# Weight chunks of a decoder layer loaded two at a time: one transfer of 2 MB instead of two of 1 MB

## The chip, the cores and the metric

The kernel runs on all eight cores of one Trainium2 chip. Each core has a TensorE (PE), a VectorE (DVE), a ScalarE (ACT), a GpSimd (POOL) and a SyncE (SP), which here issues the DMA transfers, and 16 DMA engines that carry them. The metric is the device time of the slowest core in microseconds (us); lower is better. All eight cores run the same program on different rows and do not talk to each other.

## The reference

One decoder layer on x of shape (1, 256, 1024) in float32. Cut to what matters:

```python
q, k, v, xr, gr = split(x @ w_in)                     # w_in: 1024 x 2560, five parts of 512 columns
attn = causal_attention_with_alibi(q, k, v)           # 8 heads of 64; one block of 256 keys
lru  = rg_lru(causal_conv4(xr)) * gelu(gr)            # gated linear recurrence over positions
x1   = layer_norm(2**0.25 * x + concat(attn, lru) @ w_out)       # w_out: 1024 x 1024
h    = square(relu(x1 @ w_up + b_up))                            # w_up: 1024 x 4096
out  = layer_norm(2**0.25 * x1 + h @ w_down + b_down)            # w_down: 4096 x 1024
```

## The kernel before

Each core computes 32 of the 256 output rows. It repeats what needs all positions (keys, values, the recurrence) and reads all the weights: 46 chunks of 128 partitions x 2048 floats, 1 MB each, 8 KB in each partition. Chunks 0 and 1 are for the recurrence input, 2 and 3 for keys, 4 to 9 for queries, values and gates, 10 to 13 are `w_out`, 14 to 29 `w_up`, 30 to 45 `w_down`. In memory each chunk is one unbroken block.

The chunks go through a ring in the on-chip memory. Chunk n lives in slot n % 17. SP issues all loads in program order (lines 184 to 200), and before it loads chunk n it waits until chunk n - 17 has been used (`used`); the engines count uses on semaphores such as `up_used` and `down_used`. Each slot has a semaphore of its own (`slot_in`), and `arrived(n)` is the wait on it. The bias and norm rows share the memory of slots 15 and 16, so chunk 15 also waits for `spread_ok`.

The order on each engine is the order in the text. In the last stage PE runs `down(f)` for f = 0 to 31 (line 417). Two values of f use one chunk: f = 24, 25 use chunk 42, f = 26, 27 chunk 43, f = 28, 29 chunk 44, f = 30, 31 chunk 45. Each f is four matmuls of 32 output rows and 256 columns; the trace shows each of them as two records, so x8 is one f and x16 one chunk. PE waits for a chunk where its first f begins. Chunk 45 comes in four pieces (`last_in`), and PE waits for each piece as it needs it.

After some f PE also runs transposes of the identity whose result nobody reads (`keep_busy`, line 437). The table sets how many after which f:

```python
WARM = {23: 3, 24: 3, 25: 3, 26: 3, 27: 6, 29: 3}
```

They stand in PE's queue like other work. Behind `down(31)` come a chain of small steps for the second layer norm on DVE, PE and ACT (lines 680 to 697) and the store of the output.

Of the kernel before, what the change touches and what calls it, by code (L numbers as in the profile page):

```python
# [23 lines left out]
P = 128  # L24
SEQ = 256
D = 1024
# [6 lines left out]
OWN = SEQ // CORES  # L33
FIRST_OWN = SEQ - OWN
G = P // OWN
KT = D // P
JT = LRU_W // P
QW = D // G
UB = FF // (G * 512)
LAST = [(0, QW // 2), (QW // 2, QW * 3 // 4), (QW * 3 // 4, QW)]  # L40
CHUNK = 2048
RING = 17
BLK = 64
WARM = {23: 3, 24: 3, 25: 3, 26: 3, 27: 6, 29: 3}
ALPHA = 2.0 ** 0.25
# [5 lines left out]
XR0, K0, Q0, V0, GR0, OUT0, UP0, DN0 = 0, 2, 4, 6, 8, 10, 14, 30  # L51
N_CHUNKS = 46
# [10 lines left out]
def hybrid_layer(nc, xt_d, w_in_d, w_out_d, w_up_d, w_dn_d, gate_d, par_d, rows_d, out_d):  # L63
    with ExitStack() as ctx:
        def sb(name, shape):
            return ctx.enter_context(nc.sbuf_tensor(name, shape, F32))

        def sem(name):
            return ctx.enter_context(nc.semaphore(name))


        ring = sb("ring", [P, RING, CHUNK])
        xt = sb("xt", [P, KT, SEQ])
        xq = sb("xq", [P, QW])
        par = sb("par", [P, N_PAR])

        rows = ring[0:G, RING - 2:, :].rearrange("p r c -> p (r c)")[:, 0:N_ROWS]
        ident = sb("ident", [P, P])
# [3 lines left out]
        beyond = sb("beyond", [P, 2, SEQ])  # L82
        spread = sb("spread", [P, N_ROWS])
        gate_w = sb("gate_w", [P, 2, JT, P])
# [7 lines left out]
        vs = sb("vs", [P, SEQ // P, ATT_W])  # L92
        q_rows = sb("q_rows", [P, P])
        qt = sb("qt", [P, HEADS, OWN])
        g_rows = sb("g_rows", [P, P])
        prob = sb("prob", [P, 2, SEQ])

        gate_c = prob[:, :, :].rearrange("p a (j c) -> p a j c", j=JT)
        prob_t = sb("prob_t", [P, 2, 2, P])
        neg_max, sums, r_sums = sb("neg_max", [P, 2]), sb("sums", [P, 2]), sb("r_sums", [P, 2])  # L100
        cat = sb("cat", [P, KT, OWN])

        z, scaled = (kt[:, 2 * n:2 * n + 2, :] for n in range(2))
        row_sum, neg_local, mean, off, off_sq, sq_sum, dev, r_dev = (
            sb(n, [P, 2]) for n in ("row_sum", "neg_local", "mean", "off", "off_sq", "sq_sum", "dev", "r_dev"))
        base_sum, base_mean, neg_var = (sb(n, [P, 1]) for n in ("base_sum", "base_mean", "neg_var"))
        part_stats, quarter, quarter_w = sb("part_stats", [P, 6]), sb("quarter", [P, 2]), sb("quarter_w", [P, P])
        whole = sb("whole", [P, 2])
        eps, warm = sb("eps", [P, 1]), sb("warm", [P, 1])

        x1, res2, squares, x1_t = (root[:, n * QW:(n + 1) * QW] for n in range(4))
        x1_t = x1_t.rearrange("p (b c) -> p b c", b=2)

        h_in, h_rows = (t[:, :].rearrange("p (u c) -> p u c", u=UB) for t in (gate_r, gate_i))
        h_t = decay[:, :].rearrange("p (u b c) -> p u b c", u=UB, b=4)
        y = sb("y", [P, QW])
        bank = [ctx.enter_context(nc.psum_tensor(f"bank{n}", [P, 512], F32)) for n in range(8)]


        slot_in = [sem(f"slot_in{n}") for n in range(RING)]  # L120
        last_in = [sem(f"last_in{n}") for n in range(1 + len(LAST))]
        xt_in = sem("xt_in")
        par_in, rows_in, gate_in, out_done = sem("par_in"), sem("rows_in"), sem("gate_in"), sem("out_done")
        zeros_ok, zero_gate_ok, gate_w_ok = sem("zeros_ok"), sem("zero_gate_ok"), sem("gate_w_ok")
        spread_w_ok, ident_ok, mean_w_ok, away_ok, warm_ok = sem("spread_w_ok"), sem("ident_ok"), sem("mean_w_ok"), sem("away_ok"), sem("warm_ok")
        mask_ok, xq_ok, xq_out = sem("mask_ok"), sem("xq_ok"), sem("xq_out")
# [26 lines left out]
        def slot(n):  # L153
            return ring[:, n % RING, :]

        def arrived(n):

            return slot_in[n % RING], 16 * (n // RING + 1)

        def used(n):  # L160

            if n < K0:
                return xr_ok, 2 * (n - XR0 + 1)
            if n < Q0:
                return k_ok, 2 * (n - K0 + 1)
            if n < V0:
                return q_ok, 1
            if n < GR0:
                return v_ok, 2
            if n < OUT0:  # L170
                return gr_ok, 1
            if n < UP0:
                return mix_used, n - OUT0 + 1
            if n < DN0:
                return up_used, n - UP0 + 1
            return down_used, n - DN0 + 1
# [4 lines left out]
        @block.sync  # L181
        def _(sy):

            sy.dma_start(slot(0), w_in_d[0]).then_inc(slot_in[0], 16)
            sy.dma_start(xt[:, :, :], xt_d).then_inc(xt_in, 16)
            sy.dma_start(rows, rows_d).then_inc(rows_in, 16)
            sy.dma_start(par[:, :], par_d).then_inc(par_in, 16)
            for n in range(1, N_CHUNKS):
                src = (w_in_d[n] if n < OUT0 else w_out_d[n - OUT0] if n < UP0 else w_up_d[n - UP0] if n < DN0
                       else w_dn_d[n - DN0])  # L190
                if n == RING - 2:
                    sy.wait_ge(spread_ok, N_ROWS // 512)
                if n >= RING:
                    sy.wait_ge(*used(n - RING))
                if n == N_CHUNKS - 1:

                    for h, c in enumerate([slice(0, D)] + [slice(D + G * a, D + G * b) for a, b in LAST]):
                        sy.dma_start(slot(n)[:, c], src[:, c]).then_inc(last_in[h], 16)
                else:
                    sy.dma_start(slot(n), src).then_inc(slot_in[n % RING], 16)  # L200
                if n == 1:
                    sy.dma_start(gate_c, gate_d).then_inc(gate_in, 16)
            sy.wait_ge(y_ok, 1)
            sy.dma_start(out_d, y[:, :]).then_inc(out_done, 16)
            sy.wait_ge(out_done, 16)


        @block.gpsimd
        def _(pool):
            GP = nc.gpsimd  # L210

            GP.memset(spread_w[:, :], 1.0).then_inc(spread_w_ok, 1)
            pool.wait_ge(spread_w_ok, 1)
            GP.affine_select(out=spread_w[:, :], in_=spread_w[:, :], compare_op=ALU.is_ge, fill=0.0, base=0,
                             pattern=[[1, P]], channel_multiplier=-OWN).then_inc(spread_w_ok, 1)
            pool.wait_ge(spread_w_ok, 2)
            GP.affine_select(out=spread_w[:, :], in_=spread_w[:, :], compare_op=ALU.is_ge, fill=0.0, base=OWN - 1,
                             pattern=[[-1, P]], channel_multiplier=OWN).then_inc(spread_w_ok, 1)
            GP.memset(xrp[:, :, 0:TAPS - 1], 0.0).then_inc(zeros_ok, 1)
            GP.memset(qt[:, :, :], 0.0).then_inc(zeros_ok, 1)  # L220
            GP.memset(eps[:, :], LN_EPS).then_inc(zeros_ok, 1)
            GP.memset(ident[:, :], 0.0).then_inc(ident_ok, 1)
            pool.wait_ge(ident_ok, 1)
            GP.affine_select(out=ident[:, :], in_=ident[:, :], compare_op=ALU.not_equal, fill=1.0, base=0,
                             pattern=[[-1, P]], channel_multiplier=1).then_inc(ident_ok, 1)

            GP.iota(mask[:, :], [[1, SEQ]], base=-FIRST_OWN, channel_multiplier=-1,
                    allow_small_or_imprecise_dtypes=True).then_inc(away_ok, 1)

            GP.memset(gate_w[:, :, :, :], 0.0).then_inc(zero_gate_ok, 1)  # L230
            pool.wait_ge(zero_gate_ok, 1)
            pool.wait_ge(gate_in, 16)
            for h in range(2):
                r = slice(h * BLK, (h + 1) * BLK)
                if h == 1:
                    pool.wait_ge(gate_w_ok, 1)
                GP.tensor_copy(gate_w[r, :, :, r], gate_c[r]).then_inc(gate_w_ok, 1)
            pool.wait_ge(gate_w_ok, 2)
            GP.memset(mean_w[:, :], 0.0).then_inc(mean_w_ok, 1)
            for n in range(G):  # L240
                pool.wait_ge(mean_w_ok, n + 1)
                GP.affine_select(out=mean_w[:, :], in_=mean_w[:, :], compare_op=ALU.not_equal, fill=1.0 / D,
                                 base=-OWN * n, pattern=[[0, G], [-1, OWN]], channel_multiplier=1).then_inc(mean_w_ok, 1)
            pool.wait_ge(mean_w_ok, G + 1)
            GP.tensor_scalar(quarter_w[:, :], mean_w[:, :], float(QW), None, ALU.mult).then_inc(quarter_w_ok, 1)


        @block.tensor
        def _(pe):
# [13 lines left out]
            for j in range(JT):  # L263
                pe.wait_ge(*arrived(XR0 + j // 2))
                if j == 2:
                    pe.wait_ge(spread_w_ok, 3)
                    pe.wait_ge(rows_in, 16)
                    spread_rows(0)
                if j >= 2:
                    pe.wait_ge(xr_out, j - 1)  # L270
                channels(XR0 + j // 2, j, bank[j % 2][:, 0:SEQ], xr_ok)

            def keys(j):
                pe.wait_ge(*arrived(K0 + j // 2))
                if j >= 2:
                    pe.wait_ge(k_out, j - 1)
                channels(K0 + j // 2, j, bank[2 + j % 2][:, 0:SEQ], k_ok)
# [489 lines left out]
```

## Time and profile before

| | |
|---|---|
| median of the runs | 164.27 us (164.07 to 164.48) |
| profiled execution, its own time | 165.11 us |
| its span, slowest core (core 0) | 163.4 us |
| spans of cores 1 to 7 | 159.7, 161.0, 161.7, 161.1, 162.0, 159.9, 160.2 us |
| PE busy on core 0 | 123.4 us, 76% |
| bytes read from HBM by one core | 49.6 MB, 304 GB/s over the span |

The span goes from the first to the last instruction of a core; the device time of an execution is 1.7 us longer here, for what lies around it. Times in the rows are microseconds from the start of the span. DMA share is the mean busy share of the 16 DMA engines, PEclk the granted clock of TensorE as a part of 2.4 GHz. An issue of a DMA and its landing are different things: the first is SP's instruction, the second the moment when all 16 engines have written their part and PE's wait is over.

### The profile page before, as it was taken

The page shows a single profiled execution, that of the slowest core. Times are in us where ns is not written, and L with a number is a line of the kernel's source. Part 1 is how long each engine was busy: PE and PEld are TensorE (multiplying, and loading weights), DVE is VectorE, ACT ScalarE, POOL GpSimd, SP SyncE. Part 2 cuts the span into 40 slices and gives each one's busy share as a digit, 9 for nine tenths or more (in the row PEclk, how much of TensorE's full clock was granted, in tenths as well). Part 3 has the DMA queues.
Part 4 walks back from the last instruction along what each step waited for, and adds up shares of the span by engine and source line. Part 5 has one row for each costly group of instructions (what it writes and reads, how often), then busy time and mean ns, then how long its engine had stood idle before and what let it go on. Part 6 is the DMA issues. An engine that isn't in the chain of part 4 may idle for free.

```text
span 163.4 us, 2081 instructions; the slowest of 8 cores (159.7 to 163.4 us)
## 1 busy us (share of the span) xinstructions
PE 123.4 (76%) x897; PEld 65.3 (40%) x897; DVE 32.2 (20%) x89; ACT 29.6 (18%) x56; POOL 6.1 (4%) x22
## 2 busy tenths in 40 slices
PE   0029999999999899999489993558744855669771
PEld 0017868478888543466222220013311211213340
DVE  0006039920030496111500300031000000000023
ACT  3000020420599706071200010000100000000000
POOL 7000510000000000000000000000000000000000
PEclk9999999968999999999858888555655555555885
DMA  4999999999999999999999999999999999999500
GB/s 118 239 299 296 336 345 327 331 347 327 335 359 331 341 319 333 359 319 331 331 333 331 351 307 325 329 361 351 313 333 343 333 343 335 327 343 280 204 14 32
DMA packets 7649, 49.87 MB, mean 305 GB/s; under 512 B 980, under 2 KB 1364, under 8 KB 1748
## 3 DMA queue, kind: packets, MB, share of 16 engines
q1 hardware_dynamic: 7640, 49.74, 92.6%
q8 instruction: 7, 0.11, 0.3%
q14 instruction: 2, 0.02, 0.0%
HBM read 49.60 MB, written 0.13 MB: 304 GB/s over the span
## 4 chain that ended last, share of the span: by engine, by line
DMA 46%; PE 45%; SPq 5%; DVE 2%; issue 1%; ACT 0%
DMA ring<-w_dn_dram 22%; PE bank L259 20%; DMA ring<-w_up_dram 18%; PE bank L325 9%; DMA xt<-xt_dram 6%; SPq L200 5%; PE bank L252 3%; PE bank L417 2%; PE bank L305 2%; PE bank L292 2%; PE bank L372 2%; PE bank L437 1%; PE bank L394 1%; PE bank L359 1%; PE bank L339 1%
## 5 line engine op out<-in xcount | busy, mean ns | idle before, releaser
L259 PE MATMUL bank<-xt,ring 128*128 128x256 f32 x128 | 33.1, 423 | 11.4 <-DMA xt<-xt_dram 11.4
L417 PE MATMUL bank<-ring,decay 128*32 128x256 f32 (+2 forms) x272 | 28.1, 556 | 13.5 <-DMA ring<-w_dn_dram 13.4
L259 PEld LDWEIGHTS bank<-xt,ring 128*128 128x128 f32 x128 | 27.2, 215 | 17.4 <-DMA xt<-xt_dram 11.4
L394 PE MATMUL bank<-ring,root 128*32 128x512 f32 x128 | 20.6, 785 | 5.8 <-DMA ring<-w_up_dram 5.4
L417 PEld LDWEIGHTS bank<-ring,decay 128*32 128x32 f32 x272 | 9.4, 146 | 29.7 <-DMA ring<-w_dn_dram 20.2
L325 PE MATMUL bank<-ring,xt 128*128 128x512 f32 x32 | 14.2, 595 | 0.0
L394 PEld LDWEIGHTS bank<-ring,root 128*32 128x32 f32 x128 | 4.0, 130 | 20.0 <-DMA ring<-w_up_dram 10.4
L680 DVE BATCH_NORM_STATS2 part_stats<-bank 128x6 f32<-128x256 f32 x1 | 0.4, 432 | 47.5 <-PE bank L417 47.5
L325 PEld LDWEIGHTS bank<-ring,xt 128*128 128x128 f32 x32 | 5.9, 191 | 7.1 <-issue 7.1
L534 ACT ACTIVATE dev<-neg_var,eps 128x1 f32<-128x1 f32 x1 | 0.3, 294 | 43.3 <-DVE neg_var L689 43.3
L532 ACT COPY decay<-bank 128x512 f32<-128x512 f32 x2 | 1.2, 586 | 33.5 <-PE bank L401 33.5
L668 DVE TENSOR_TENSOR gate_r<-bank,spread 128x512 f32<-128x512 f32 x2 | 1.4, 692 | 25.7 <-PE bank L394 25.7
L581 DVE SCALAR_TENSOR_TENSOR xc<-xrp,par,xc 128x256 f32<-128x256 f32 x12 | 5.8, 485 | 0.4
L252 PE MATMUL bank<-ring,spread_w 4*128 4x512 f32 x10 | 4.8, 608 | 0.0
L437 PE MATMUL bank<-ident 128*128 128x128 f32 x21 | 4.7, 352 | 0.0
L437 PEld LDWEIGHTS bank<-ident 128*128 128x128 f32 x21 | 2.8, 169 | 3.6 <-issue 3.6
L475 ACT COPY xrp<-bank 128x256 f32<-128x256 f32 x4 | 1.5, 373 | 14.0 <-PE bank L259 14.0
L305 PE MATMUL bank<-ring,xt 128*32 128x128 f32 x128 | 3.9, 274 | 0.0
L597 DVE TENSOR_TENSOR gate_i<-gate_i,xc 128x1024 f32<-128x1024 f32 x1 | 1.2, 1226 | 13.4 <-ACT gate_i L490 13.4
L305 PEld LDWEIGHTS bank<-ring,xt 128*32 128x32 f32 x128 | 3.4, 110 | 1.1 <-issue 1.1
L372 PE MATMUL bank<-ring,cat 128*32 128x256 f32 x64 | 3.7, 380 | 0.0
L292 PE MATMUL bank<-xc,gate_w 128*128 128x256 f32 x16 | 3.6, 379 | 0.0
(129 smaller groups left out, 81.7 us busy)
## 6 DMA issues: line engine op xcount, KB each, us to landing
ring<-w_up_dram SPq DMA_DIRECT2D x16, 1024.0 KB, 27.6
ring<-w_dn_dram SPq DMA_DIRECT2D x15, 1024.0 KB, 34.7
ring<-w_in_dram SPq DMA_DIRECT2D x10, 1024.0 KB, 22.2
ring<-w_out_dram SPq DMA_DIRECT2D x4, 1024.0 KB, 34.5
xt<-xt_dram SPq DMA_DIRECT2D x1, 1024.0 KB, 10.1
ring<-w_dn_dram SPq DMA_DIRECT2D x1, 512.0 KB, 33.0
prob<-gates_dram SPq DMA_DIRECT2D x1, 256.0 KB, 13.5
ring<-w_dn_dram SPq DMA_DIRECT2D x1, 256.0 KB, 31.2
```

The lines of the kernel that those rows point to most:

```text
L200: sy.dma_start(slot(n), src).then_inc(slot_in[n % RING], 16)
L252: pe.matmul(bank[2 + n][:, :], spread_w[:, :], rows[:, 512 * n:512 * (n + 1)], start=True, stop=True).then_inc(spread_ok, 1)
L259: i = pe.matmul(dst, w[:, j % 2, k, :], xt[:, k, :], start=k == 0, stop=k == KT - 1)
L292: i = pe.matmul(bank[(0, 1, 6, 7)[j]][:, n * SEQ:(n + 1) * SEQ], gate_w[:, n, j, :], xc[:, j * SEQ:(j + 1) * SEQ], start=True, stop=True)
L305: i = pe.matmul(dst[g * OWN:(g + 1) * OWN, 0:P], xt[:, k, FIRST_OWN:], w[:, k % 4, g * P:(g + 1) * P], start=k == 0, stop=k == KT - 1)
L325: i = pe.matmul(bank[4 + s][:, :], xt[:, k, s * P:(s + 1) * P], w[:, k % 4, :], start=k == 0, stop=k == KT - 1)
L339: i = pe.matmul(bank[2 + n][g * OWN:(g + 1) * OWN, 0:SEQ], qt[:, h, :], kt[:, h // 2, :], start=True, stop=True)
L372: i = pe.matmul(bank[3][g * OWN:(g + 1) * OWN, 0:QW], cat[:, k, :], w[:, n % 2, g * QW:(g + 1) * QW], start=n == 0, stop=n == KT - 1)
L394: i = pe.matmul(bank[4 + u][g * OWN:(g + 1) * OWN, :], x1_t[:, k % 2, (k // 2) * OWN:(k // 2 + 1) * OWN], w[:, g, :], start=k == 0, stop=k ...
L417: i = pe.matmul(bank[1][g * OWN:(g + 1) * OWN, a:c], h_t[:, u, b, g0 * OWN:(g0 + 1) * OWN], w[:, G * a + g * (c - a):G * a + (g + 1) * (c ...
L437: pe.transpose(bank[7][:, 0:P], ident[:, :], ident[:, :])
L581: V.scalar_tensor_tensor(dst, xrp[:, j, t:t + SEQ], par[:, c:c + 1], bias_t[:, j, :] if t == 0 else dst, ALU.mult, ALU.add).then_inc(conv_ ...
```

## The change

Chunks 2 to 43 are loaded two at a time: an even chunk and the one behind it go by one DMA instruction of 2 MB into two neighbouring slots. In every partition that is a row of 8 KB from one chunk and a row of 8 KB from the next; the two rows lie 1 MB apart in memory. The ring has 18 slots, so that a pair never wraps round, and 9 semaphores, one for each pair of slots. `arrived` gives the same semaphore and the same count for both chunks of a pair. Before pair (n, n + 1) SP waits for the use of chunk n - 17. Chunks 0, 1, 44 and the four pieces of 45 stay single, and the transfers keep their order.

```diff
-RING = 17
+RING = 18
+PAIRS = RING // 2
...
         def arrived(n):
 
-            return slot_in[n % RING], 16 * (n // RING + 1)
+            if n < 2:
+                return first_in[n], 16
+            pair = n // 2
+            return pair_in[pair % PAIRS], 16 * (pair // PAIRS + (pair % PAIRS > 0))
...
-            for n in range(1, N_CHUNKS):
...
+            for n in range(2, N_CHUNKS - 2, 2):
...
                 if n == RING - 2:
                     sy.wait_ge(spread_ok, N_ROWS // 512)
                 if n >= RING:
-                    sy.wait_ge(*used(n - RING))
...
+                    sy.wait_ge(*used(n + 1 - RING))
+                sy.dma_start(ring[:, n % RING:n % RING + 2, :],
+                             w[k:k + 2].rearrange("n p c -> p n c")).then_inc(pair_in[n // 2 % PAIRS], 16)
+            n = N_CHUNKS - 2
+            sy.wait_ge(*used(n - RING))
+            sy.dma_start(slot(n), w_dn_d[n - DN0]).then_inc(pair_in[n // 2 % PAIRS], 16)
+            n = N_CHUNKS - 1
+            sy.wait_ge(*used(n - RING))
```

To make room for the 18th slot, small buffers now share memory with others: `g_rows` with `q_rows`, `prob_t` and `cat` with `gate_w`, `y`, `part_stats`, `quarter`, `whole` and `quarter_w` with `beyond`. One wait is added, on POOL, so that `quarter_w` isn't written before `beyond` has been read:

```diff
             pool.wait_ge(mean_w_ok, G + 1)
+            pool.wait_ge(mask_ok, 5)
             GP.tensor_scalar(quarter_w[:, :], mean_w[:, :], float(QW), None, ALU.mult).then_inc(quarter_w_ok, 1)
```

No compute instruction is added, dropped or moved. What SP issues is different. First its queue before, from the loads of `w_in` on, each row one kind of DMA with its wait:

```order
L200 DMA ring<-w_in_dram 128x2048 x8
L200 DMA ring<-w_out_dram 128x2048 x4
L200 DMA ring<-w_up_dram 128x2048
L200 DMA ring<-w_up_dram 128x2048 [waits spread_ok]
...
L200 DMA ring<-w_dn_dram 128x2048 [waits up_used] x14
L198 DMA ring<-w_dn_dram 128x1024 [waits up_used]
```

The same stretch of SP's queue in the changed kernel:

```order
L204 DMA ring<-w_in_dram 128x2x2048 x4
L204 DMA ring<-w_out_dram 128x2x2048 x2
L204 DMA ring<-w_up_dram 128x2x2048
L204 DMA ring<-w_up_dram 128x2x2048 [waits spread_ok]
...
L204 DMA ring<-w_dn_dram 128x2x2048 [waits up_used] x6
L208 DMA ring<-w_dn_dram 128x2048 [waits up_used]
L213 DMA ring<-w_dn_dram 128x1024 [waits up_used]
```

Two transfers have become one everywhere but at the end. On PE the order is as before, but the waits name other semaphores. Before, from f = 24 (chunk 42) on:

```order
131 L417 MATMUL bank<-ring,decay 32x256 [waits slot_in8]
132 L417 MATMUL bank<-ring,decay 32x256 x3
133 L437 MATMUL bank<-ident 128x128 x3
134 L417 MATMUL bank<-ring,decay 32x256 x4
135 L437 MATMUL bank<-ident 128x128 x3
136 L417 MATMUL bank<-ring,decay 32x256 [waits slot_in9]
...
141 L417 MATMUL bank<-ring,decay 32x256 [waits slot_in10]
```

And in the changed kernel:

```order
131 L429 MATMUL bank<-ring,decay 32x256 [waits pair_in3]
132 L429 MATMUL bank<-ring,decay 32x256 x3
133 L449 MATMUL bank<-ident 128x128 x3
134 L429 MATMUL bank<-ring,decay 32x256 x4
135 L449 MATMUL bank<-ident 128x128 x3
136 L429 MATMUL bank<-ring,decay 32x256 [waits pair_in3]
...
141 L429 MATMUL bank<-ring,decay 32x256 [waits pair_in4]
```

The rows for chunks 42 and 43 (131 and 136) now wait for the same event, and the row for chunk 44 (141) still has one of its own.

## Rows read from the trace of the kernel before

**Rows 1.** Core 0 by windows: start and end, length, then the named columns.

```profile
core 0: us, PE busy (x) PEld busy (x) DVE busy (x) ACT busy (x) POOL busy (x), PEclk, DMA share, GB/s
50.00:70.00 20.00, 19.39 (x140) 10.26 (x138) 8.82 (x17) 9.68 (x18) 0.00 (x0) 1.00 1.01 338
70.00:77.00 7.00, 6.75 (x151) 4.88 (x153) 1.24 (x4) 3.63 (x5) 0.00 (x0) 1.00 0.97 328
77.00:90.00 13.00, 10.27 (x83) 3.57 (x76) 2.54 (x11) 1.24 (x4) 0.00 (x0) 0.75 0.99 331
125.00:145.00 20.00, 11.88 (x100) 3.65 (x96) 0.00 (x0) 0.00 (x0) 0.00 (x0) 0.50 1.00 333
145.00:150.00 5.00, 4.29 (x30) 1.80 (x30) 0.00 (x0) 0.00 (x0) 0.00 (x0) 0.50 1.00 325
150.00:158.00 8.00, 7.11 (x84) 3.42 (x86) 0.00 (x0) 0.00 (x0) 0.00 (x0) 0.80 0.48 143
```

**Rows 2.** The page: GB/s in 40 slices of 4.1 us each.

```profile
GB/s 118 239 299 296 336 345 327 331 347 327 335 359 331 341 319 333 359 319 331 331 333 331 351 307 325 329 361 351 313 333 343 333 343 335 327 343 280 204 14 32
```

**Rows 3.** PE on core 0 in order of time: start, duration, line, count, wait before.

```profile
82.40 12.89 PE L394 MATMUL bank<-ring,root 128*32 128x512 f32 x88 [0.46 <-ACT root L529]
142.20 1.93 PE L417 MATMUL bank<-ring,decay 128*32 128x256 f32 x16 [1.06 <-DMA ring<-w_dn_dram]
145.53 1.94 PE L417 MATMUL bank<-ring,decay 128*32 128x256 f32 x16 [1.39 <-DMA ring<-w_dn_dram]
147.39 0.90 PE L437 MATMUL bank<-ident 128*128 128x128 f32 x3
148.47 1.08 PE L417 MATMUL bank<-ring,decay 128*32 128x256 f32 x8 [0.18 <-DMA ring<-w_dn_dram]
149.49 0.89 PE L437 MATMUL bank<-ident 128*128 128x128 f32 x3
150.31 0.73 PE L417 MATMUL bank<-ring,decay 128*32 128x256 f32 x8
150.97 0.62 PE L437 MATMUL bank<-ident 128*128 128x128 f32 x3
152.49 0.74 PE L417 MATMUL bank<-ring,decay 128*32 128x256 f32 x8 [0.89 <-DMA ring<-w_dn_dram]
153.15 0.62 PE L437 MATMUL bank<-ident 128*128 128x128 f32 x3
153.70 0.74 PE L417 MATMUL bank<-ring,decay 128*32 128x256 f32 x8
154.37 1.01 PE L437 MATMUL bank<-ident 128*128 128x128 f32 x6
155.31 1.26 PE L417 MATMUL bank<-ring,decay 128*32 128x256 f32 x16
156.50 0.62 PE L437 MATMUL bank<-ident 128*128 128x128 f32 x3
157.04 1.26 PE L417 MATMUL bank<-ring,decay 128*32 128x256 f32 x32
```

**Rows 4.** Core 0 by narrower windows around two bursts of PE, columns as in Rows 1.

```profile
112.70:116.10 3.40, 3.40 (x32) 1.58 (x24) 0.00 (x0) 0.00 (x0) 0.00 (x0) 0.50 1.01 328
116.10:119.50 3.40, 1.53 (x18) 0.45 (x16) 0.00 (x0) 0.59 (x1) 0.00 (x0) 0.81 1.00 323
119.50:122.90 3.40, 1.93 (x16) 0.59 (x16) 0.00 (x0) 0.00 (x0) 0.00 (x0) 0.50 0.97 340
150.20:153.60 3.40, 2.51 (x23) 1.01 (x22) 0.00 (x0) 0.00 (x0) 0.00 (x0) 0.81 0.90 260
```

**Rows 5.** PE on core 2 in order of time, columns as in Rows 3.

```profile
149.32 0.90 PE L437 MATMUL bank<-ident 128*128 128x128 f32 x3
150.15 0.98 PE L417 MATMUL bank<-ring,decay 128*32 128x256 f32 x8
153.08 1.07 PE L417 MATMUL bank<-ring,decay 128*32 128x256 f32 x16
```

**Rows 6.** DVE on core 0: the last step that reads `beyond`.

```profile
33.41 0.43 DVE L593 TENSOR_TENSOR mask<-mask,beyond 128x256 f32<-128x256 f32 x1
```

More of the change, by code:

```diff
@@ L94, in hybrid_layer @@
         qt = sb("qt", [P, HEADS, OWN])
-        g_rows = sb("g_rows", [P, P])
+        g_rows = q_rows
         prob = sb("prob", [P, 2, SEQ])
         gate_c = prob[:, :, :].rearrange("p a (j c) -> p a j c", j=JT)
-        prob_t = sb("prob_t", [P, 2, 2, P])
+        gate_flat = gate_w[:, :, :, :].rearrange("p n j c -> p (n j c)")
+        prob_t = gate_flat[:, 0:4 * P].rearrange("p (n s c) -> p n s c", n=2, s=2)
         neg_max, sums, r_sums = sb("neg_max", [P, 2]), sb("sums", [P, 2]), sb("r_sums", [P, 2])
-        cat = sb("cat", [P, KT, OWN])
+        cat = gate_flat[:, 4 * P:4 * P + KT * OWN].rearrange("p (k t) -> p k t", k=KT)
         z, scaled = (kt[:, 2 * n:2 * n + 2, :] for n in range(2))
@@ L106, in hybrid_layer @@
         base_sum, base_mean, neg_var = (sb(n, [P, 1]) for n in ("base_sum", "base_mean", "neg_var"))
-        part_stats, quarter, quarter_w = sb("part_stats", [P, 6]), sb("quarter", [P, 2]), sb("quarter_w", [P, P])
-        whole = sb("whole", [P, 2])
-        eps, warm = sb("eps", [P, 1]), sb("warm", [P, 1])
+        part_stats, quarter, quarter_w = beyond[:, 1, P:P + 6], beyond[:, 1, P + 8:P + 10], beyond[:, 1, 0:P]
+        whole = beyond[:, 1, P + 16:P + 18]
+        eps_warm = sb("eps_warm", [P, 2])
+        eps, warm = eps_warm[:, 0:1], eps_warm[:, 1:2]
         x1, res2, squares, x1_t = (root[:, n * QW:(n + 1) * QW] for n in range(4))
@@ L115, in hybrid_layer @@
         h_t = decay[:, :].rearrange("p (u b c) -> p u b c", u=UB, b=4)
-        y = sb("y", [P, QW])
+        y = beyond[:, 0, :]
         bank = [ctx.enter_context(nc.psum_tensor(f"bank{n}", [P, 512], F32)) for n in range(8)]
-        slot_in = [sem(f"slot_in{n}") for n in range(RING)]
+        pair_in = [sem(f"pair_in{n}") for n in range(PAIRS)]
+        first_in = [sem(f"first_in{n}") for n in range(2)]
         last_in = [sem(f"last_in{n}") for n in range(1 + len(LAST))]
@@ L182, in _ @@
         def _(sy):
-            sy.dma_start(slot(0), w_in_d[0]).then_inc(slot_in[0], 16)
+            sy.dma_start(slot(0), w_in_d[0]).then_inc(first_in[0], 16)
             sy.dma_start(xt[:, :, :], xt_d).then_inc(xt_in, 16)
@@ L187, in _ @@
             sy.dma_start(par[:, :], par_d).then_inc(par_in, 16)
-            for n in range(1, N_CHUNKS):
-                src = (w_in_d[n] if n < OUT0 else w_out_d[n - OUT0] if n < UP0 else w_up_d[n - UP0] if n < DN0
-                       else w_dn_d[n - DN0])
+            sy.dma_start(slot(1), w_in_d[1]).then_inc(first_in[1], 16)
+            sy.dma_start(gate_c, gate_d).then_inc(gate_in, 16)
+            for n in range(2, N_CHUNKS - 2, 2):
+                w, k = ((w_in_d, n) if n < OUT0 else (w_out_d, n - OUT0) if n < UP0 else (w_up_d, n - UP0) if n < DN0
+                        else (w_dn_d, n - DN0))
                 if n == RING - 2:
@@ L193, in _ @@
                 if n >= RING:
-                    sy.wait_ge(*used(n - RING))
[L195 to L202, printed above, removed]
+                    sy.wait_ge(*used(n + 1 - RING))
[6 more added lines that the diff above has]
+            sy.wait_ge(*used(n - RING))
+            for h, c in enumerate([slice(0, D)] + [slice(D + G * a, D + G * b) for a, b in LAST]):
+                sy.dma_start(slot(n)[:, c], w_dn_d[n - DN0, :, c]).then_inc(last_in[h], 16)
             sy.wait_ge(y_ok, 1)
```

## The prediction

> **What bounds the kernel now.** I read the spans of the cores first, since the metric is the slowest: core 0 with 163.4 us, 1.4 us above the next. Then the windows of core 0 [rows 1]. The reader is to see in the DMA column that the 16 engines are busy all the time from 50 us to 150 us (shares of 0.97 to 1.01 at 325 to 338 GB/s), also at 70 to 77 us, when SP stands longest in front of a used slot. So the stream of weights never runs dry for want of an issued transfer, and from the point where PE has caught up with it the weights' arrival sets the pace: in 125:145 PE is busy for 11.88 of 20 us only.
>
> Then the end, in PE's own order of time [rows 3]. Up to f = 22 there is a wait on `w_dn_dram` before each chunk. The last such wait ends at 152.49 us, when chunk 43 lands. From there on PE works without a gap until 157.04 + 1.26 = 158.30 us: chunk 44 and the four pieces of chunk 45 come while PE is busy with what stands before them. So at the end the two streams are almost level: the transfers are nearly done, with the engines' share at 0.48 in 150:158 [rows 1], and PE is the one that finishes. What follows, 158.3 to 163.4, is the chain of the second layer norm and the store, 5.1 us, and nothing in the change touches it.
>
> This says what to ask of the change: not how many transfers SP issues, but when chunks 42 to 45 land, and how much work PE has to do from the landing that it waits for last.
>
> **The sum runs on the profiled execution:** 165.11 us, 1.7 us around a span of 163.4. That is 0.84 us above the median of the runs, 164.27. I carry differences over to the median.
>
> **1. The stream's total time.** The same bytes go in the same order in rows of 8 KB. What goes away is 21 completions. The DMA share of 1.00 leaves no idle time between transfers to be won; if a completion costs anything, it is inside the busy time (rival C). Nearest rows for a bound: the steady windows move 333 GB/s [rows 1], and of the single slices from the 23rd on, in which only weights of the last two stages move, the best has 361 and the worst before the end 307 [rows 2]. 42 chunks of 1.049 MB are 44.0 MB: 132.3 us at 333 GB/s, 122.0 at 361, 143.5 at 307. So the ends are -10.3 and +11.2 us. A single slice isn't what a whole stream can hold, as slices of 313 and 361 stand side by side with the same kind of transfer in them, and the two long windows of 20 us at 333 and 338 differ by 1.5%. I take 0, and keep half of the upper end and the 325 GB/s of 145:150 for the range (135.5 us, +3.2).
>
> The Trainium skill ("DMA: Bandwidth & Descriptors", sections on the measured sizes and on the rules for kernel authors) puts a fixed cost of about 2 us on each transfer, gives 341 GB/s for 1 MB and 425 GB/s for 16 MB by a single core, and says to coalesce. An estimate by that page, 2 us saved for each of 21 pairs, would be 42 us; the row with the DMA share of 1.00 speaks against it, since the fixed cost of one transfer already lies beside the data of the next.
>
> **2. SP and the ring.** A pair waits for the use of chunk n - 17, which is what its first chunk waited for before, and the second chunk waited for a later one. So no transfer is allowed later than before, and the 18th slot only lets half of them be issued earlier. The DMA share of 0.97 in 70:77 is the deepest point [rows 1]: 0.2 us to win at most. I take 0.
>
> **3. Early and middle landings.** The first chunk of each pair is announced with the second, one chunk later: 1.049 MB at 333 GB/s are 3.15 us. Chunks 2 to 29 are on hand long before use: PE runs 11 chunks of `w_up` in one piece of 12.89 us from 82.40 [rows 3]. In the down stage PE works for 1.94 us on a chunk and has 3.15 us until the next. With pairs it works for 3.88 us and has 6.3. It waits for longer, half as often, and is through before the next pair. Cost 0 up to chunk 41, whatever the total of the waits says.
>
> **4. The end.** The pair (42, 43) is announced when chunk 43 lands, by step 1 at the same 152.49 us. Before, f = 24 and 25 with their 6 transposes were done from 148.47 to 151.6, in the time in which chunk 43 was still coming. Now they come behind it. The cover is gone, and what is late next is PE itself. Its work from 152.49 on before was 158.30 - 152.49 = 5.81 us. Added is, start to start at the clock that it had there, 0.67 us for an f (153.70 to 154.37) and 0.55 for 3 transposes (153.15 to 153.70): 2 x (0.67 + 0.55) = 2.44 us. None of it can hide: chunks 44 and 45 are on hand when PE gets there, as they were 2.4 us earlier. **+2.4 us** on core 0, PE's end at 160.7.
>
> **5. The clock.** The granted clock was 0.50 (the lower level, 1.2 GHz) all through the down stage and rose to 0.81 at about 150.2, after PE had been at work from 145.53 with 0.2 us of waiting [rows 3, 4]. In the changed kernel a block of work begins at the same 145.5 us: chunks 40 and 41, 3.88 us, and 3 transposes, 0.90, until 150.3. Then PE waits for 2.2 us. A like pattern is there at 111 to 120 us: 3.4 us of full work at 0.50, then 0.81 with 1.53 us of work in it, then back to 0.50 [rows 4]. So it is open whether f = 24 begins at the higher or the lower clock. The lower one costs, start to start, 1.02 us for an f (148.47 to 149.49) and 0.82 for 3 transposes (149.49 to 150.31). If it lasts until the transposes of f = 27 are done: 4 x 1.02 + 5 x 0.82 = 8.18 us instead of 5.26, +2.9. If it lasts to the end: 3.68 + 1.02 + 0.82 + 1.02 + 1.64 + 1.93 + 0.82 + 1.93 = 12.9 us instead of 8.25, +4.6. I take +0.5, a fifth of the first, because the clock at the start of the burst is as likely high as low and a low one needn't last that long; the ends are 0 and +4.6. The Trainium skill ("TensorE: Matmul & The Clock Gate", section on oscillation) tells of loops that fall back to the lower clock at each wait for a transfer. By that +2.9 would be the likeliest, and rows 4 bear it out in part.
>
> **6. Other cores.** On core 2 PE came to chunk 43 only at 150.15, though it had been on hand, and waited once more, for chunk 44, at 153.08 [rows 5]. There the cover is thicker: the extra work first fills that wait. So on such cores I expect +1 us and core 0 stays the slowest.
>
> **7. Shared buffers and POOL's wait.** `gate_w`, `q_rows` and `beyond` have their last readers long before the new tenants are written; the only new wait, POOL's, ends when DVE has read `beyond` at 33.84 us [rows 6]. Behind it in POOL's queue stands one instruction, the scaling into `quarter_w`, and PE asks for that only after all of `w_up`. Cost 0.
>
> **The sum:** 0 + 0 + 0 + 2.4 + 0.5 = +2.9 us. Profiled execution 168.0, against the median **167.2 us**, 1.8% slower. A measurement of this kernel can tell about 2% from no change.
>
> **The rivals.**
> - A, nothing is seen. If PE is at core 2's point on the slowest core (43 long on hand when PE gets to it), or the landing of the last chunk sets the end, the extra work disappears in a wait. For it: cores 1 to 7 are within 3.7 us and some of them waited for chunk 44. Against it: core 0 waited for 43 and for nothing behind it. It gives 164.3, up to 165.3 with core 2's +1.
> - B, low clock in the last block: the burst of 3.88 us and a wait of 2.4 us bring the clock down before the work that counts. 164.27 + 2.44 + 2.9 = 169.6. For it: the window at 119.5 [rows 4]; against it: the transposes that fill up 145 to 150.
> - C, the stream gets faster, because a completion costs something inside the busy time and half of them go: half of the bound of 10.3 us, with the end of point 4: 164.27 - 5.2 + 2.4 = 161.5; with the whole bound 156.4. For it: only that slices differ so much. Against it: the DMA share.
> - D, the stream gets slower, since each engine now jumps by 1 MB between two rows: +3.2 + 2.4, 169.9.
> - That the change doesn't do what it says: the pair would land, but PE would find its first chunk early. PE's order shows one semaphore for both, so no chance.
>
> **Chances.** Forecast 0.50 (166.2 to 168.4, of which 0.17 lies above 167.55), A 0.15, B 0.15, C 0.12 (of which 0.09 is faster by over 2%, below 160.98, as its price runs from there down to the whole bound), D 0.08. Faster by over 2%: 0.09. Slower by over 2%: 0.17 + 0.15 + 0.08 = 0.40. Within 2%: 0.51. The range leaves out most of C and the outer parts of B and D: **161.5 to 170.0**.
>
> **What would show it.** In the profile of the changed kernel: the DMA share at 1.00 and 333 GB/s in 125:145 (step 1). In the down stage x32 in one piece on PE, with waits of about 2.4 us between (step 3). The last wait of PE on `w_dn_dram` before f = 24 at about 152.5, then f = 24 to 31 without a wait (step 4), at a PEclk of 0.8 or more (step 5) or of 0.5 (B). PE's end on core 0 at 160.7. The prediction is wrong if chunk 43 lands much earlier or later than 152.4, or if PE still waits for chunk 44 or 45.

## The result: 2% slower, and the profile after

The changed kernel takes 167.77 us (median of 11 runs, 167.3 to 169.23), the kernel before 164.37 (10 runs, 163.62 to 165.73): ratio 1.021, 95% interval 1.017 to 1.024. So it is slower beyond doubt; whether by a little less or a little more than 2% the interval leaves open. The forecast was 167.2 with a range of 161.5 to 170.0.

A few executions of these kernels are some per cent slower, with the four cores of one die at a lower clock; the ratios, and the mean spans further down, leave them out.

The profiled execution took 167.4 us with a span of 165.7 on core 0, again the slowest. First the windows of core 0, which answer to [rows 1]:

```profile
core 0: us, PE busy (x) PEld busy (x) DVE busy (x) ACT busy (x) POOL busy (x), PEclk, DMA share, GB/s
50.00:70.00 20.00, 19.39 (x140) 10.37 (x139) 8.81 (x17) 9.81 (x18) 0.00 (x0) 1.00 1.01 323
70.00:77.00 7.00, 6.75 (x151) 4.78 (x153) 1.24 (x4) 3.63 (x5) 0.00 (x0) 1.00 1.01 322
125.00:145.00 20.00, 11.09 (x104) 4.68 (x108) 0.00 (x0) 0.00 (x0) 0.00 (x0) 0.54 1.00 335
145.00:150.00 5.00, 2.99 (x31) 1.26 (x23) 0.00 (x0) 0.00 (x0) 0.00 (x0) 0.81 0.96 333
150.00:158.00 8.00, 7.21 (x47) 2.96 (x47) 0.00 (x0) 0.00 (x0) 0.00 (x0) 0.57 0.58 192
```

Up to 150 us the DMA engines are about as full as before (shares of 0.96 to 1.01) and carry 322 to 335 GB/s, before 325 to 338: in 125:145 it is 335 against 333, in 50:70 it is 323 against 338. For each pair two transfers became one, and the stream didn't get faster. What differs most is the PEclk in the last two rows: before it was 0.50 at 145 to 150 and 0.80 after it, now 0.81 and then 0.57. The high clock came with the last work on chunk 41, lasted through most of the wait and was gone for the work behind it.

PE on core 0 in order of time (start, duration, line, count, wait before) answers to [rows 3]:

```profile
138.04 3.64 PE L429 MATMUL bank<-ring,decay 128*32 128x256 f32 x32 [2.64 <-DMA ring<-w_dn_dram]
144.31 3.20 PE L429 MATMUL bank<-ring,decay 128*32 128x256 f32 x32 [2.63 <-DMA ring<-w_dn_dram]
147.44 0.55 PE L449 MATMUL bank<-ident 128*128 128x128 f32 x3
150.79 1.08 PE L429 MATMUL bank<-ring,decay 128*32 128x256 f32 x8 [2.80 <-DMA ring<-w_dn_dram]
151.80 0.90 PE L449 MATMUL bank<-ident 128*128 128x128 f32 x3
152.63 1.08 PE L429 MATMUL bank<-ring,decay 128*32 128x256 f32 x8
...
156.33 1.03 PE L429 MATMUL bank<-ring,decay 128*32 128x256 f32 x8
157.29 0.88 PE L449 MATMUL bank<-ident 128*128 128x128 f32 x6
158.10 1.07 PE L429 MATMUL bank<-ring,decay 128*32 128x256 f32 x16
159.10 0.55 PE L449 MATMUL bank<-ident 128*128 128x128 f32 x3
159.57 1.08 PE L429 MATMUL bank<-ring,decay 128*32 128x256 f32 x32
```

The reader is to see the last wait, before f = 24 at 150.79, and then eight values of f and 18 transposes in one block to 159.57 + 1.08 = 160.65 us, with no wait in it. That is 9.86 us of work behind the last landing that PE waits for; before it was 5.81 from 152.49 on, because f = 24 and 25 had been done while chunk 43 was coming [rows 3]. The first f of the block takes 1.08 us, as at the clock of 0.50; the work goes faster only from the transposes at 157.29 on.

On core 6, the fastest, the block began at the high clock, which is 1.00 there (an f takes 0.64 us; at 0.81 it takes 0.74):

```profile
150.01 0.64 PE L429 MATMUL bank<-ring,decay 128*32 128x256 f32 x8 [1.64 <-DMA ring<-w_dn_dram]
150.58 0.55 PE L449 MATMUL bank<-ident 128*128 128x128 f32 x3
...
156.00 1.08 PE L429 MATMUL bank<-ring,decay 128*32 128x256 f32 x32
```

It was done at 157.08, after 7.07 us. Three cores (3, 4, 6) began like this, core 3 for its first f only, and five (0, 1, 2, 5, 7) began at the low clock; the spans of the first are 162.1 to 162.8 us, those of the others 163.9 to 165.7. The metric takes the slowest of eight.

### The profile page after: what moved, and what is told of

Same layout as the page of the kernel before. It is cut to its first block, busy times and chain, and to the rows that moved or that the text cites. A ratio compares the mean times of both kernels' runs of the same rounds, so it can differ in the third digit from the quotient of the medians.

```text
span 165.7 us, 2061 instructions; the slowest of 8 cores (162.1 to 165.7 us)
## 1 busy us (share of the span) xinstructions
PE 120.2 (73%) x897; PEld 66.0 (40%) x897; DVE 32.2 (19%) x89; ACT 29.6 (18%) x56; POOL 6.1 (4%) x22
## 2 busy tenths in 40 slices
DMA packets 7313, 49.87 MB, mean 301 GB/s; under 512 B 644, under 2 KB 1028, under 8 KB 1412
## 4 chain that ended last, share of the span: by engine, by line
DMA 50%; PE 46%; DVE 2%; issue 0%; ACT 0%; SPq 0%
DMA ring<-w_dn_dram 25%; PE bank L271 20%; DMA ring<-w_up_dram 18%; PE bank L337 8%; DMA xt<-xt_dram 6%; PE bank L429 4%; PE bank L264 3%; PE bank L449 2%; PE bank L317 2%; PE bank L304 2%; PE bank L406 1%; PE bank L384 1%; PE bank L371 1%; PE bank L351 1%; PE bank L327 0%
## 5 line engine op out<-in xcount | busy, mean ns | idle before, releaser
L429 PE MATMUL bank<-ring,decay 128*32 128x256 f32 (+2 forms) x272 | 26.5, 547 | 16.0 <-DMA ring<-w_dn_dram 16.0
L406 PE MATMUL bank<-ring,root 128*32 128x512 f32 x128 | 19.7, 763 | 8.6 <-DMA ring<-w_up_dram 8.1
L429 PEld LDWEIGHTS bank<-ring,decay 128*32 128x32 f32 x272 | 10.5, 150 | 29.4 <-DMA ring<-w_dn_dram 16.5
L384 PE MATMUL bank<-ring,gate_w 128*32 128x256 f32 x64 | 3.7, 380 | 0.0
```

Of the source, the lines that this page charges most:

```text
L384: i = pe.matmul(bank[3][g * OWN:(g + 1) * OWN, 0:QW], cat[:, k, :], w[:, n % 2, g * QW:(g + 1) * QW], start=n == 0, stop=n == KT - 1)
L406: i = pe.matmul(bank[4 + u][g * OWN:(g + 1) * OWN, :], x1_t[:, k % 2, (k // 2) * OWN:(k // 2 + 1) * OWN], w[:, g, :], start=k == 0, stop=k ...
L429: i = pe.matmul(bank[1][g * OWN:(g + 1) * OWN, a:c], h_t[:, u, b, g0 * OWN:(g0 + 1) * OWN], w[:, G * a + g * (c - a):G * a + (g + 1) * (c ...
```

## The experiments

Each ratio is to the kernel before, run beside it on the same chip; it is taken from the single runs and need not be the quotient of the two medians. Chips differ. The kernel before took 160.90 us beside the runs that measured 160.98, 164.55, 161.17 and 161.51; 162.52 beside 165.75, 162.89, 164.01 and 161.69; 163.94 beside 165.01, 164.68, 165.59 and 163.73. So ratios are compared, and times only within a group. The two kernels at 1.021 and 1.022 ran four times each, the others six times or more.

### Is it the end? Chunks 42 and 43 single again

```diff
-            for n in range(2, N_CHUNKS - 2, 2):
+            for n in range(2, N_CHUNKS - 4, 2):
...
+            for n in (N_CHUNKS - 4, N_CHUNKS - 3):
+                sy.wait_ge(*used(n - RING))
+                sy.dma_start(slot(n), w_dn_d[n - DN0]).then_inc(late_in[n - 42], 16)
```

> The changed kernel, but chunks 42 and 43 are loaded one by one again, each with a semaphore of its own; chunks 2 to 41 still come in pairs. Theory (the end): PE does the work of f = 24 and 25 behind the landing of chunk 43 instead of before it, and it begins at the lower clock. Then this kernel is back at the time of before, 164.4 (164.0 to 165.3), with f = 24 beginning about 3 us before f = 26 and both behind a wait. Rival (the stream): pairs make the whole stream slower, about 1 us by the landings of the two profiles, and the rest of the 3.4 us is in it too; then it stays near 167.8, or at 165.5 to 167 if the stream has a part in it. Rival (clock): the bursts of the pairs 38 to 41 leave the clock low, which costs 1 to 2 us however 42 and 43 come; then it is at 165.5 to 166.5.

Measured: 160.98 us, ratio 1.002 (0.999 to 1.005). Twenty of the 21 pairs are still there, and the loss is gone. PE on its slowest core, 4:

```profile
144.73 0.55 PE L455 MATMUL bank<-ident 128*128 128x128 f32 x3
145.21 0.64 PE L435 MATMUL bank<-ring,decay 128*32 128x256 f32 x8
...
147.74 0.64 PE L435 MATMUL bank<-ring,decay 128*32 128x256 f32 x8 [0.38 <-DMA ring<-w_dn_dram]
148.31 0.55 PE L455 MATMUL bank<-ident 128*128 128x128 f32 x3
148.79 0.64 PE L435 MATMUL bank<-ring,decay 128*32 128x256 f32 x8
149.36 0.88 PE L455 MATMUL bank<-ident 128*128 128x128 f32 x6
151.74 1.07 PE L435 MATMUL bank<-ring,decay 128*32 128x256 f32 x16 [1.51 <-DMA ring<-w_dn_dram]
```

f = 24 runs at 145.21, even without the wait that I had expected, and f = 26 waits for its own chunk at 147.74. PE then waits once more, for chunk 44. The clock is high from 144.7 on, though the pairs up to 41 came in bursts, so the bursts alone cost nothing that shows at the end.

### The opposite cut: one pair only

All chunks single in the ring of 18, only 42 and 43 by one transfer:

```diff
+                if n == N_CHUNKS - 4:
+                    sy.dma_start(ring[:, n % RING:n % RING + 2, :], w_dn_d[n - DN0:n - DN0 + 2].rearrange(
+                        "n p c -> p n c")).then_inc(slot_in[(n + 1) % RING], 16)
```

> All chunks single in the ring of 18 slots, except that 42 and 43 come by one transfer of 2 MB with one semaphore: the smallest part of the change that should hold the whole loss. Theory (the end): 3.4 to 3.7 us slower than before (ratio 1.02), less up to 1 us if single chunks up to 41 leave the clock high at the start of f = 24, since PE is then at work in steadier steps. Rival: it takes all the pairs, through the stream or the bursts; then it is within 1 us of before.

Measured: 165.75 us, ratio 1.021 (1.016 to 1.025). One pair out of 21 holds the whole loss. The credit for steadier steps that I allowed for didn't come. On its slowest core, 3:

```profile
148.73 1.08 PE L428 MATMUL bank<-ring,decay 128*32 128x256 f32 x8 [3.90 <-DMA ring<-w_dn_dram]
```

f = 24 begins after a wait of 3.90 us and takes 1.08, the low clock. All eight cores began it so, after waits of 3.48 to 4.17 us.

### Transfer or announcement?

The kernel before, its transfers untouched, but PE waits at an even chunk for the odd one behind it:

```diff
         def arrived(n):
 
+            if 2 <= n < N_CHUNKS - 2:
+                n = n | 1
             return slot_in[n % RING], 16 * (n // RING + 1)
```

> The kernel before with all its transfers of 1 MB, the ring of 17 and its semaphores, but PE waits at an even chunk from 2 to 42 for the odd chunk behind it. So only the moment at which PE learns of a chunk is that of the pairs. Theory (the end): the whole loss is here, 167.8 (167.0 to 168.5), with f = 24 to 31 in one block without a wait. Rival (the stream): transfers of 2 MB cost 1 us or more by themselves; then this kernel is faster than the changed one by that, 165.5 to 166.8.

Measured: 164.55 us, ratio 1.022 (1.017 to 1.027). With all transfers of 1 MB the loss is the same. PE on its slowest core, 6, has the block of the changed kernel:

```profile
147.88 1.08 PE L419 MATMUL bank<-ring,decay 128*32 128x256 f32 x8 [1.79 <-DMA ring<-w_dn_dram]
148.89 0.90 PE L439 MATMUL bank<-ident 128*128 128x128 f32 x3
...
156.70 1.08 PE L419 MATMUL bank<-ring,decay 128*32 128x256 f32 x32
```

From 147.88 to 157.78 it is 9.90 us, where the changed kernel had 9.86. So the size of the transfer isn't what costs the 2%; that PE hears of chunk 42 only with chunk 43 is.

### Memory, and the 18th slot

Single chunks with the ring, the shared buffers and GpSimd's wait of the changed kernel.

> All chunks single as in the kernel before, but with the ring of 18 slots, the shared small buffers and the wait on GpSimd of the changed kernel. All my theories say that memory and the 18th slot do nothing: 164.4, within 0.5 us of before. If the shared buffers or the other addresses cost something, it shows here as up to 3.4 us.

Measured: 161.17 us, ratio 0.999 (0.995 to 1.002). No cost that can be told from none.

### Longer rows in memory

Like the first experiment, with the weights of each pair laid out so that a partition reads one row of 16 KB:

```diff
-                sy.dma_start(ring[:, n % RING:n % RING + 2, :],
-                             w[k:k + 2].rearrange("n p c -> p n c")).then_inc(...)
+                sy.dma_start(ring[:, n % RING:n % RING + 2, :].rearrange("p n c -> p (n c)"),
+                             w[k:k + 2].rearrange("n p c -> (n p c)").rearrange("(p m) -> p m", p=P)).then_inc(...)
```

> As the run with chunks 42 and 43 single (ratio 1.002), but the weights of each pair lie in memory so that a partition's part of both chunks is one row of 16 KB: the 2 MB transfer reads one unbroken block instead of rows 1 MB apart. Theory (the stream is held by what the engines and the memory can carry, not by the number of transfers or rows): no change, ratio 0.997 to 1.005. Rival (the jump of 1 MB between rows costs, or longer rows carry faster): the stream ends earlier by 1 us or more, ratio 0.99 or less.

Measured: 162.89 us, ratio 1.001 (0.998 to 1.004). The packets show that the rows are longer; here for its slowest core:

```profile
DMA packets 4769, 49.87 MB, mean 309 GB/s; under 512 B 660, under 2 KB 1044, under 8 KB 1428
```

The changed kernel has 7313 packets. A third fewer packets, and no time won by it.

### The transposes on the path

The changed kernel, `WARM = {23: 3, 29: 3}`: 15 transposes less behind the last pair's landing.

> The changed kernel without the 15 transposes behind f = 24 to 27, whose result nobody reads (the 3 behind f = 23 and the 3 behind f = 29 stay). Theory (the end): PE has 15 transposes less behind the landing of the last pair, 4.1 us by the changed profile (0.82 to 0.84 us for three at the lower clock); the work left may run at the lower clock for longer, up to 1.5 us back, and chunk 45 lands at about 156.5, where the wait for it then sets the end. So 164.5 to 166, 2 to 3 us faster than the changed kernel. Rival (the stream): the landings set the end, the transposes are beside it, 167.8.

Measured: 161.51 us, ratio 1.004 (1.001 to 1.007); 1.7% of the 2.1% come back. On its slowest core, 0:

```profile
147.75 5.17 PE L429 MATMUL bank<-ring,decay 128*32 128x256 f32 x48 [3.15 <-DMA ring<-w_dn_dram]
152.86 0.62 PE L449 MATMUL bank<-ident 128*128 128x128 f32 x3
153.41 1.26 PE L429 MATMUL bank<-ring,decay 128*32 128x256 f32 x32
```

PE is done 6.92 us after the landing, 3 us sooner than with the transposes.

### The clock by itself

The changed kernel with 12 transposes added behind f = 23, in the wait for the last pair, and none removed:

```diff
-WARM = {23: 3, 24: 3, 25: 3, 26: 3, 27: 6, 29: 3}
+WARM = {23: 15, 24: 3, 25: 3, 26: 3, 27: 6, 29: 3}
```

> The changed kernel with 15 instead of 3 transposes behind f = 23: PE is busy during most of the wait for the pair 42, 43. This is work added, 12 transposes of 0.17 to 0.28 us each, 2.1 to 3.4 us, in a wait of 2.8 us. Theory (clock as an equal part of the loss): f = 24 begins at the higher clock on most cores, and the block from f = 24 to the end takes about 7 to 8 us instead of 9.9; so 1.3 to 2.5 us faster than the changed kernel, ratio to before 1.005 to 1.013. Rival (only the amount of work counts, the slow clock at the start is not what the slowest core pays for): no gain, ratio 1.02 or more.

Measured: 164.01 us, ratio 1.009 (1.006 to 1.012). More work, and 1.2% faster than the changed kernel's 1.021. On its slowest core, 0:

```profile
145.09 2.84 PE L449 MATMUL bank<-ident 128*128 128x128 f32 x15
147.85 0.73 PE L429 MATMUL bank<-ring,decay 128*32 128x256 f32 x8
148.52 0.62 PE L449 MATMUL bank<-ident 128*128 128x128 f32 x3
...
154.84 1.26 PE L429 MATMUL bank<-ring,decay 128*32 128x256 f32 x32
```

f = 24 takes 0.73 us and not 1.08, and the block is 8.25 us (147.85 to 156.10) and not 9.86. That is to the hundredth the 5.81 + 2.44 of step 4, the sum at a clock of 0.81, though slightly above the 7 to 8 us that I expected of the run. It doesn't count from the landing: PE came out of the 15 transposes without a wait, so here the pair was there already. All eight cores began f = 24 at the high clock (0.64 or 0.74 us), where in the changed kernel three did. The kernel is still 0.9% slower than the one before, some 1.5 us.

### Both, and does it beat the kernel before?

The changed kernel with `WARM = {23: 15, 29: 3}`.

> The changed kernel with 15 transposes behind f = 23 and none behind f = 24 to 27: the filling work stands in front of the last pair's landing instead of behind it. Theory: both parts of the loss are gone, PE reaches chunk 44 before or soon after it lands, and the landings set the end: the time of before within 0.3%. Against the run without the 15 late transposes (ratio 1.004) it wins up to 0.5 us by the clock. If the stream of pairs had a cost of its own, it would stay above before by it.

Measured: 161.69 us, ratio 0.995 (0.992 to 0.999). It looked like a win, so the same kernel ran again, on another chip, with more rounds:

> The same kernel as the run that bridged the wait and dropped the late transposes (ratio 0.995, interval 0.992 to 0.999), with more rounds, to see whether it is faster than the kernel before. If it is, 0.993 to 0.998; if that was chance, 1.000.

Measured: 165.01 us, ratio 1.004 (1.000 to 1.008). The win isn't confirmed; the two intervals don't even touch. What differs between them isn't the end, since PE is done within 0.4 us of the last landing in the mean of the cores both times. Without the last 3 transposes as well:

> The same, also without the 3 transposes behind f = 29: 15 behind f = 23 and no others. They take 0.55 us between chunk 44 and chunk 45, and PE went from them into chunk 45 without a wait. If PE is still what ends last, this wins up to 0.5 us more, 0.990 to 0.995; if the landing of the last piece does, nothing.

Measured: 164.68 us, ratio 1.004 (1.001 to 1.008). No further gain: the landings set the end, and on seven of the eight cores PE waits for chunk 45.

### The same transposes in the kernel before

The kernel before with `WARM = {23: 3, 29: 3}`.

> The kernel before, without its 15 transposes behind f = 24 to 27. With single chunks they stand mostly in waits. Two effects against each other: 9 transposes less behind chunk 43's landing, 1.6 us at the clock they had, on the cores where PE ends last; and the clock, which they raised at 150 us, may stay low to the end, +1.9 us for the 8 values of f at most. I expect 1.000 to 1.006.

Measured: 165.59 us, ratio 1.011 (1.008 to 1.015), worse than I expected. Its slowest core, 6, by windows and in order of time:

```profile
145.00:150.00 5.00, 3.59 (x27) 1.10 (x19) 0.00 (x0) 0.00 (x0) 0.00 (x0) 0.50 1.01 341
150.00:160.00 10.00, 7.15 (x69) 3.40 (x69) 0.99 (x4) 0.00 (x0) 0.00 (x0) 0.50 0.39 121
153.55 1.93 PE L417 MATMUL bank<-ring,decay 128*32 128x256 f32 x16 [1.55 <-DMA ring<-w_dn_dram]
156.25 1.94 PE L417 MATMUL bank<-ring,decay 128*32 128x256 f32 x32
```

The clock stays at 0.50 to the end on this core. Chunk 45 then takes 1.94 us, not 1.26. The same 15 transposes whose loss wins 1.7% in the changed kernel cost 1.1% here when they are taken away. In single steps they fill waits and raise the clock; behind a pair they stand on the path.

And the kernel before without those behind f = 27 and 29, `WARM = {23: 3, 24: 3, 25: 3, 26: 3}`.

> The kernel before, without the 9 transposes behind f = 27 and f = 29, but with the 12 behind f = 23 to 26, which raise the clock. PE is 1.5 us less behind the landing of chunk 43, so the last piece of chunk 45 sets the end on all cores: 0.993 to 1.000. If that ties with the bridged pairs, pairs have nothing to give of their own.

Measured: 163.73 us, ratio 1.000 (0.998 to 1.002). A tie. No version here is shown to beat the kernel before.

Does the stream of pairs have a small cost of its own? The time of the slowest core tells it badly. The mean span of the eight cores, over all runs of a kernel, tells more (us):

| kernel before beside it | its mean span | single chunks | pairs |
|---|---|---|---|
| 160.90 us | 158.1 | 158.3 (ring of 18) | 158.6 (42 and 43 single) |
| 162.52 us | 159.3 | | 159.2 (bridged, no late transposes), 159.9 (42 and 43 single, rows of 16 KB) |
| 163.94 us | 161.0 | 160.8 (no transposes behind 27 and 29) | 161.9 and 162.1 (the two bridged ones at 1.004) |

Kernels whose PE ends well behind the last landing are left out, as their span shows PE and not the stream. Each mean is good to 0.1 or 0.2 us. In the last row the three kernels have PE done 0.36 us behind the last landing, in the mean of the cores in their profiles. So what differs there is when the last weights land: by the DMA completions in the traces at 155.5 us with single chunks, and at 156.3 and 156.6 with pairs. On that chip the pairs, or the ring that comes with them, cost the stream some 1.1 us, on the first at least 0.3, and on the second one kernel shows nothing and the other 0.5. This also separates the 0.995 from the 1.004 of the same kernel: its mean span is 0.1 us below that of the kernel before on one chip and 1.0 above it on the other. What makes the difference between chips is not shown.

## Why the prediction came out as it did

**Step 1, the stream keeps its time: held nearly.** The run with 20 of the 21 pairs at 1.002 (0.999 to 1.005) and the one with rows of 16 KB at 1.001 show it in the time of the kernel. Rival C (faster stream) fell, and so did D at its size (3.2 us slower). But the cost taken as 0 came out between 0 and 1.1 us by chip in the table above. Part of it doesn't reach the metric: in the run with 42 and 43 single PE ended 0.4 us behind the last landing, in the one with all chunks single 0.9.

The Trainium skill ("DMA: Bandwidth & Descriptors", the rules for kernel authors) advises to coalesce many small transfers into a large one. The transfers here had 1 MB each before the change, and the trace shows no gain from 2 MB (a DMA share of 1.00 in 125:145 with either).

**Steps 2 and 7, slots and memory: held.** The ratio is 0.999 with both and no pairs.

**Step 3, bursts cost nothing before the end: held.** The bursts are there, x32 in 3.64 us behind a wait of 2.64, as foretold, and without the last pair the ratio is 1.002 (0.999 to 1.005).

**Step 4, f = 24 and 25 fall behind the landing of chunk 43: held, and it is shown as the cause from three sides.** Only the last pair single: the loss is gone. Only the last pair: the whole loss. Only PE's waits paired: the whole loss. As PE's work in the block the size of 2.44 us is right: 8.25 us came out when the clock was made high. As time of the kernel it was too large: with the clock high on all cores the loss is some 1.5 us (0.9%). I had taken the cover from core 0 alone; how the other cores save the rest is not shown.

**Step 5, the clock: this is the term that was mis-sized most.** I took +0.5 us on the ground that high and low are as likely at the start of the burst; even odds on the +2.9 alone would have been +1.45. On core 0 the low clock lasted to about 157.2. From f = 24 to the transposes of f = 27 the block took 7.31 us (150.79 to 158.10) where 5.26 were counted, +2.05; behind that it ran faster than before (1.07 us for chunk 44 at a clock of 1.00, not 1.26 at 0.81), which gave back 0.44. Together +1.6, 9.86 us instead of 8.25. Bridging the wait gave back 1.2% of the time, some 1.9 us. What I left out is that the metric is the slowest of eight cores. With even odds on each, one of the eight begins low practically always; here it was five, and with the single pair all eight. In the terms of the prediction this is rival B's mechanism, in part: the low clock ended before f = 27 was through, at +2.05 us and not +2.9.

**Step 6, the other cores gain only +1 and core 0 stays slowest: the first half missed.** The reading behind it was wrong. This is the row of core 2 before chunk 44, in the kernel before:

```profile
152.10 0.88 PE L437 MATMUL bank<-ident 128*128 128x128 f32 x6
```

It ends at 152.98, and f = 28 begins at 153.08 [rows 5]. So PE stood for only 0.10 us there, with next to no wait to fill, and its end moved by 2.89 us. Of the seven only core 3 moved by about 1 (1.07); the mean of all eight is 2.95. Core 7 moved most, from 155.17 to 160.42 us, level with core 0's 160.65. Its last row before and after:

```profile
153.56 1.61 PE L417 MATMUL bank<-ring,decay 128*32 128x256 f32 x32
159.34 1.08 PE L429 MATMUL bank<-ring,decay 128*32 128x256 f32 x32
```

**Where luck helped.** I had named 160.7 us for PE's end on core 0, and it was 160.65. But chunk 43 landed there at 150.79 and not at 152.49, 1.7 us earlier, which by my own sign counts against the prediction, and the clock cost 1.6 us in the block; the two cancel. In the time of the kernel two terms offset as well: 2.4 + 0.5 = 2.9 us were forecast, and the runs give some 1.5 with the clock made high and some 1.9 for the clock, 3.4 together. The split is rough, as the 12 added transposes are work too and made PE late on some cores.

**Rival A, nothing is seen,** fell with the interval of 1.017 to 1.024.

## What to carry to other kernels

Here the transfers were queued deep enough that the DMA engines never stood idle. Fusing them won nothing in the stream (on one chip it cost some 1.1 us there), and it made each piece of work wait for the last byte of a larger one. That was free wherever PE would wait again later, and cost the lost overlap at the last pair. So work out the price of a fusion at the end of the stream, and keep the last transfers small. Filler work that holds the clock up belongs in front of the last landing that its engine waits for, not behind it; once the late filler was gone, bridging the wait added nothing that a second measurement confirmed (1.004 with it on one chip, 1.004 without it on another). And where the clock can be high or low when a block begins, the time is that of the worst of the cores.

## What the runs showed of the hardware that I had not expected

On the slowest core of the changed kernel, of the one with a single pair and of the one with paired waits, f = 24 began at the low clock after waits of 2.80, 3.90 and 1.79 us (1.08 us for an f instead of 0.64 to 0.74). Twelve more transposes in such a wait made the changed kernel some 1.9 us (1.2%) faster. The Trainium skill ("TensorE: Matmul & The Clock Gate", section on oscillation) describes loops that begin cold after each wait; the trace of the changed kernel agrees for five cores out of eight, while cores 3, 4 and 6, after waits of 2.21, 1.68 and 1.64 us, began their blocks at 0.64 us for an f.
